# Gated products kept in SBUF instead of PSUM: where a hybrid retention and MLP kernel writes its short-lived intermediates

### What is the reference?

```
p   = modulate(x, shift1, scale1) @ w_in            # one projection, 3072 columns
mix = concat(retention(p), conv_module(p)) @ w_out
x   = layer_norm(alpha * x + gate1 * mix)
h   = squared_relu(modulate(x, shift2, scale2) @ w_ff1)   # 4096 wide
x   = layer_norm(alpha * x + gate2 * (h @ w_ff2))
```

### Which lines change?

Three intermediates that were written in place in their PSUM bank go to buffers in SBUF: the modulated stream (`mod32`, two buffers of 128x512), the gated mixer output (`z_t`, one) and the gated MLP output (`y_t`, two). The bank is released when it has been read: `mod_in` takes the place of `split_in` for TensorE, and `z_read` and `y_read` are now raised by the product; the add has a semaphore or link of its own. ScalarE's `modulate_step` gets a wait for the split of two steps before, and VectorE's product in `share` one for the add of two halves before. No instruction is added to or removed from any engine's arithmetic.

```diff
--- before.py
+++ after.py
@@ -246,7 +246,7 @@
         counts[name] = ret_steps
     for name in "h_done relu_done h_sq h_high h_split".split():
         counts[name] = hidden
-    for name in "y_done y_gated y_read".split():
+    for name in "y_done y_read y_add".split():
         counts[name] = shares
 
     pairs = {"g_st": 8 * ret_steps, "o_st": 8 * ret_steps}
@@ -353,17 +353,20 @@
         dist = inter.rearrange("p (a b) -> p a b", b=P)
         ident_s = o_out[:, 0, :]
 
+        mod32 = carver(YA + 4096, WORK)(2, 512)
         y = carver(YA, WORK)
         rows = y(4, 512)
         gate_row = y(2, 512)
         g_in = y(2, 512)
         cv_in = y(2, 4, P)
         sq = y(512)
+        z_t = y(512)
         ln1_rows = work[:, YA:YA + 2 * D].rearrange("p (a b) -> p a b", b=D)
         y = carver(YA, WORK)
         gate2 = y(2, D)
         relu = y(2, 512)
         y(D)
+        y_t = y(2, 512)
         ada_whole = work[:, YA + 2 * D:YA + 6 * D].rearrange("p (a b) -> p a b", a=2)[:, :, D:2 * D]
         ln2_rows = ada_whole
         ada_first = [plain[:, i * D:(i + 1) * D] for i in range(ADA_PIECES_FIRST)]
@@ -820,7 +823,7 @@
                     ln_source_ready(pe, l, which, t0 + n - 1)
                 nb = 4 if which else 5
                 if j >= nb:
-                    pe.wait_ge(S["split_in"], s0["split_in"] + base + j - nb + 1)
+                    pe.wait_ge(S["mod_in"], s0["mod_in"] + base + j - nb + 1)
                 for i in range(n):
                     mm = nc.tensor.transpose(tr_bank(which, j)[:, i * P:(i + 1) * P], X[:, t0 + i, k * P:(k + 1) * P], ident)
                 mm.then_inc(S["tr_in"], 1)
@@ -1055,9 +1058,10 @@
                 s0, base = BEFORE[l], N_IN0 * which
                 t0, n, k = in_chunks(l, which)[j]
                 act.wait_ge(S["tr_in"], s0["tr_in"] + base + j + 1)
+                if j >= 2:
+                    act.wait_ge(S["split_in"], s0["split_in"] + base + j - 1)
                 cd = cond_of(t0)
-                stream = tr_bank(which, j)[:, 0:n * P]
-                nc.scalar.activation(stream, stream, ACT.Identity,
+                nc.scalar.activation(mod32[:, j % 2, 0:n * P], tr_bank(which, j)[:, 0:n * P], ACT.Identity,
                                      bias=modc[:, 2 * which, cd, k:k + 1], scale=modc[:, 2 * which + 1, cd, k:k + 1]).then_inc(S["mod_in"], 1)
 
             for l in range(DEPTH):
@@ -1400,7 +1404,7 @@
                 s0, base = BEFORE[l], N_IN0 * which
                 t0, n, k = in_chunks(l, which)[j]
                 cols = slice(t0 * P, (t0 + n) * P)
-                m32 = tr_bank(which, j)[:, 0:n * P]
+                m32 = mod32[:, j % 2, 0:n * P]
                 dve.wait_ge(S["mod_in"], s0["mod_in"] + base + j + 1)
                 nc.vector.tensor_copy(x_hi[:, k, cols], m32).then_inc(S["hi_in"], 1)
                 dve.wait_ge(S["hi_in"], s0["hi_in"] + base + j + 1)
@@ -1578,9 +1582,9 @@
                     if j >= 0:
                         dve.wait_ge(S["z_done"], s0["z_done"] + j + 1)
                         dve.wait_ge(S["res_in"][j % 2], s0["res_in"] + 16 * (j // 2 + 1))
-                        z = banks[2 + j % 2][:, :]
-                        link(nc.vector.tensor_tensor(z, z, gate_row[:, cond_of(T[j]), :], ALU.mult))
-                        nc.vector.scalar_tensor_tensor(X[:, T[j], 0:512], X[:, T[j], 0:512], ALPHA, z, ALU.mult, ALU.add).then_inc(S["z_read"], 1)
+                        nc.vector.tensor_tensor(z_t, banks[2 + j % 2][:, :], gate_row[:, cond_of(T[j]), :], ALU.mult).then_inc(S["z_read"], 1)
+                        dve.wait_ge(S["z_read"], s0["z_read"] + j + 1)
+                        link(nc.vector.scalar_tensor_tensor(X[:, T[j], 0:512], X[:, T[j], 0:512], ALPHA, z_t, ALU.mult, ALU.add))
                     j = st - 1
                     if 0 <= j < n:
                         dve.wait_ge(S["mix_hi"], s0["mix_hi"] + j + 1)
@@ -1595,10 +1599,9 @@
                 for st, steps_now in enumerate(beside_ln1(l)):
                     if st < n:
                         dve.wait_ge(S["z_done"], s0["z_done"] + n + st + 1)
-                        z = banks[2 + st % 2][:, :]
-                        link(nc.vector.tensor_tensor(z, z, g_in[:, cond_of(T[st]), :], ALU.mult))
-                        nc.vector.scalar_tensor_tensor(X[:, T[st], 512:D], X[:, T[st], 512:D], ALPHA, z, ALU.mult, ALU.add).then_inc(S["z_read"], 1)
+                        nc.vector.tensor_tensor(z_t, banks[2 + st % 2][:, :], g_in[:, cond_of(T[st]), :], ALU.mult).then_inc(S["z_read"], 1)
                         dve.wait_ge(S["z_read"], s0["z_read"] + n + st + 1)
+                        link(nc.vector.scalar_tensor_tensor(X[:, T[st], 512:D], X[:, T[st], 512:D], ALPHA, z_t, ALU.mult, ALU.add))
                         row_stats(st % 2, T[st], S["ln_var"])
                     if 1 <= st <= n:
                         ln_shift(l, st - 1, "ln")
@@ -1636,12 +1639,13 @@
                             yi = 2 * ti + half
                             hc = slice(half * 512, (half + 1) * 512)
                             dve.wait_ge(S["y_done"], s0["y_done"] + b * YB + (yi + 1))
-                            gated = share_bank(l, yi)[:, :]
-                            nc.vector.tensor_tensor(gated, gated, gate2[:, cond_of(t), hc], ALU.mult).then_inc(S["y_gated"], 1)
-                            dve.wait_ge(S["y_gated"], s0["y_gated"] + b * YB + (yi + 1))
-                            nc.vector.tensor_tensor(X[:, t, hc], X[:, t, hc], gated, ALU.add).then_inc(S["y_read"], 1)
+                            if yi >= 2 or not first:
+                                dve.wait_ge(S["y_add"], s0["y_add"] + b * YB + (yi - 1))
+                            nc.vector.tensor_tensor(y_t[:, yi % 2, :], share_bank(l, yi)[:, :], gate2[:, cond_of(t), hc], ALU.mult).then_inc(S["y_read"], 1)
+                            dve.wait_ge(S["y_read"], s0["y_read"] + b * YB + (yi + 1))
+                            nc.vector.tensor_tensor(X[:, t, hc], X[:, t, hc], y_t[:, yi % 2, :], ALU.add).then_inc(S["y_add"], 1)
                         if last:
-                            dve.wait_ge(S["y_read"], s0["y_read"] + b * YB + 2 * (ti + 1))
+                            dve.wait_ge(S["y_add"], s0["y_add"] + b * YB + 2 * (ti + 1))
                             row_stats(ti % 2, t, S["ln2_var"])
                             if ti >= 1:
                                 ln_shift(l, ti - 1, "ln2")
```

### What does the profiler show before the change?

One profiled execution on the slowest core, in us unless ns is written; L12 is line 12 of the kernel. 1 busy time (PEld: TensorE's weight loads), 2 busy tenths in 40 slices (PEclk: granted clock), 3 DMA queues, 4 the chain that ended last, 5 costly groups with the idle time before them and its releaser, 6 DMA issues.

```text
span 3042.6 us, 37070 instructions
## 1 busy us (share of the span) xinstructions
PE 2756.9 (91%) x13212; PEld 2239.8 (74%) x13212; DVE 2120.3 (70%) x3515; ACT 701.2 (23%) x1400; POOL 1001.1 (33%) x941
## 2 busy tenths in 40 slices
PE   5999899588999999999999599998598999999995
PEld 3777676367788888888887477786476888888884
DVE  4878663677667767767767878772767667766777
ACT  3223233333311111111111333334323111111111
POOL 1244355366111111111112544453553222222225
PEclk8999999699999999999999799999798999999997
DMA  7222322341122222222220211111422111111111
GB/s 237 86 72 73 92 75 72 113 142 31 54 77 76 69 74 78 69 72 80 67 41 19 83 59 59 59 47 32 144 80 63 48 48 48 48 48 48 48 48 55
DMA packets 245111, 215.58 MB, mean 71 GB/s; under 512 B 58336, under 2 KB 201232, under 8 KB 245008
## 3 DMA queue, kind: packets, MB, share of 16 engines
q10 hardware_dynamic: 139776, 117.46, 12.9%
q1 hardware_dynamic: 105232, 96.81, 10.4%
HBM read 191.60 MB, written 22.63 MB: 70 GB/s over the span
## 4 chain that ended last, share of the span: by engine, by line
PE 78%; DVE 11%; POOL 4%; DMA 3%; issue 2%; ACT 2%; SPq 1%; ACTq 0%; POOLq 0%; DVEq 0%
PE bank L519 14%; PE bank L521 13%; PE bank L520 13%; PE bank L977 9%; PE bank L978 9%; PE bank L979 9%; PE bank L852 2%; PE bank L853 1%; PE bank L854 1%; PE bank L587 1%; PE bank L911 1%; PE bank L910 1%; PE bank L894 1%; DMA plain_words<-in_w_ada 1%; PE bank L901 1%
## 5 line engine op out<-in xcount | busy, mean ns | idle before, releaser
L1370 POOL TENSOR_TENSOR w_lo<-raw,w_hi 128x1024 fp32r<-128x1024 f32 x120 | 288.6, 2405 | 1196.0 <-ACT w_hi L1224 1196.0
L977 PE MATMUL bank<-x_hl,w_hi 128*128 128x512 f32 (+1 forms) x1280 | 475.6, 372 | 0.0
L978 PE MATMUL bank<-x_hl,w_hi 128*128 128x512 f32 (+1 forms) x1280 | 472.9, 369 | 0.0
L979 PE MATMUL bank<-x_hl,w_lo 128*128 128x512 f32 (+1 forms) x1280 | 472.7, 369 | 0.0
L519 PE MATMUL bank<-w_hi,h_hi 128*128 128x512 f32 x1152 | 452.3, 393 | 13.6 <-DVE work L1642 13.5
L1620 DVE TENSOR_TENSOR work<-work 128x512 f32<-128x512 f32 (+1 forms) x160 | 146.1, 913 | 436.5 <-ACT work L1215 436.5
L520 PE MATMUL bank<-w_lo,h_hi 128*128 128x512 f32 x1152 | 450.1, 391 | 0.0
L521 PE MATMUL bank<-w_hi,h_lo 128*128 128x512 f32 x1152 | 450.0, 391 | 0.0
L1546 DVE SCALAR_TENSOR_TENSOR bank<-work,bank 128x512 f32<-128x512 f32 (+1 forms) x580 | 407.1, 702 | 18.9
L1642 DVE TENSOR_TENSOR work<-work,bank 128x512 f32<-128x512 f32 x576 | 396.1, 688 | 19.7
L1640 DVE TENSOR_TENSOR bank<-bank,work 128x512 f32<-128x512 f32 x576 | 398.7, 692 | 0.2
(11 more groups left out here) (142 smaller groups left out, 4377.7 us busy)
## 6 DMA issues: line engine op xcount, KB each, us to landing
raw<-in_w_ff ACTq DMA_DIRECT2D x128, 512.0 KB
work<-in_w_ada SPq DMA_DIRECT2D x48, 512.0 KB
raw<-in_w_in ACTq DMA_DIRECT2D x64, 256.0 KB
plain_words<-in_w_ada ACTq DMA_DIRECT2D x64, 256.0 KB
raw<-in_w_in ACTq DMA_DIRECT2D x16, 512.0 KB
plain_words<-in_w_ada SPq DMA_DIRECT2D x16, 512.0 KB, 12.6
raw<-in_w_out ACTq DMA_DIRECT2D x16, 512.0 KB
gate_rows<-work SPq DMA_DIRECT2D x72, 64.0 KB, 1.6
```

The lines of the kernel that those rows point to most:

```text
L977: nc.tensor.matmul(o, slot(mlp_slot(f), 0)[:, wc], x_hi[:, k, cols], start=k == 0, stop=False)
L978: nc.tensor.matmul(o, slot(mlp_slot(f), 0)[:, wc], x_lo[:, k, cols], start=False, stop=False)
L979: mm = nc.tensor.matmul(o, slot(mlp_slot(f), 1)[:, wc], x_hi[:, k, cols], start=False, stop=k == KT - 1)
L1370: nc.gpsimd.tensor_tensor(slot(mlp_slot(sl), 1), raw[:, un % 2, :], slot(mlp_slot(sl), 0).bitcast(F32), ALU.subtract).then_inc(w_ready, 1)
```

### How fast was the old version?

| | |
|---|---|
| time, median of 3 runs | 3047.03 us (3045.7 to 3048.49) |
| the profiled execution | 3045.7 us, its span 3042.6 us |
| TensorE busy (matmuls) | 2756.9 us, 91% of the span |
| VectorE busy | 2120.3 us, 70% |
| ScalarE busy | 701.2 us, 23% |
| GpSimd busy | 1001.1 us, 33% |
| mean granted TensorE clock | 0.949 of full speed |

### Faster or slower?

Slower: a run takes 1.7% more time than it did.

The changed kernel takes 3097.54 us (median of 4 runs, 3092.49 to 3100.95) against 3046.36 us (4 runs, 3044.23 to 3048.49) on the same chip: a ratio of 1.0169, 95% interval 1.0152 to 1.0184, or 51 us slower.

A forecast was written before the change was run, and what follows sets the result against it. The prediction took TensorE as the bound, busy nine tenths of the span, with VectorE 11% of the chain. Terms 0 + 27.9 + 5.9 + 14.6 - 5.0 + 2.1 = +45.5 us on 3045.7 gave 3091, range 3058 to 3122.

The forecast's parts named there:

- the half in LayerNorm 1: LayerNorm 1 beside the splitting: half of the possible blocking cost taken, +14.6 us out of 0 to 29.
- That an operation with two SBUF inputs blocks against GpSimd, and one input in PSUM frees it: VectorE beside GpSimd: whoever starts second waits; 612 adds and 88 splits newly affected, 2.77 us against 0.69.
- The prediction's addition that operations with a single input, in SBUF, are blocked too: VectorE beside GpSimd: SBUF-only single-input operations wait too, from a 128x16 operation blocked for 2.30 us.
- Last blocks, +27.9: Last MLP block of each layer: blocked adds make two tiles take 15.5 us instead of 11.0; +27.9 us.
- the 6.87 for GpSimd's small power: Last odd tile of the last blocks: GpSimd's power comes out at 9.58 instead of 6.87, +2.7 us.
- The rival of light blocking: Only the last blocks suffer, the first add wins its race, casts' gains pay the rest: +15, 3061 us; chance 0.17.
- The mixer's first half, +5.9: Mixer stage: the z add ends 0.59 us later behind GpSimd, for ten tiles over both layers; +5.9 us (0 to 12).
- LayerNorm 1 and the last chunk, +14.6 and -5.0: LayerNorm 1 beside splitting: blocked casts and subtractions, +14.6 us; last chunk of splits: earlier bank release, -5.0 us.
- Ordinary blocks, 0 with a bound of 10: Ordinary MLP blocks: 0.16 us margin covers the blocked adds, cost 0; bound 0.7 us for each of 14 blocks.
- GpSimd's end: Ordinary block of layer 0: GpSimd's operation, waiting for the first add, ends at about 8.2 us after the first matmul.
- Heads of layers, +2.1: Input splits at each layer's head: faster casts, 10.4 us, against blocking by GpSimd's weight splits, 12.5; +2.1 us (-10 to +12).
- the "faster" rival: Blocking does not hit the new operations, only casts and earlier release count: -15 us, 3030; chance 0.06.

The follow-up runs named there:

- e4: The changed kernel, but in each layer's last MLP block the gated half tile stays in its PSUM bank as before: 3067.92 us, ratio 1.0097.
- e8: The kernel before with only the mixer output changed, the z add no longer making VectorE wait for its own end: 3055.22 us, ratio 1.0040.
- e1: The kernel before with only the MLP's product and add changed, gated half tiles going to SBUF: 3072.70 us, ratio 1.0115.
- e2: The kernel before with only the input splits changed to SBUF: 3049.06 us, ratio 1.0029.
- e6: The kernel before with only the last eight split steps of each layer moved to SBUF: 3035.57 us, ratio 0.9980.
- e3: The kernel before with only the mixer's two products and adds of z changed: 3061.42 us, ratio 1.0070.
- e7: e6 with the small LayerNorm shift formed by ScalarE from a negated mean, not by VectorE: 3030.03 us, ratio 0.9953 against the kernel before.

### Why was the prediction right, and where it was not?

The forecast was 3091 us, a sum of +45.5; the medians say +51, the spans +47.6. That the sum is so close owes something to luck: in the spans the mixer came out 10 us dearer than forecast and the projections, for which no term was due, 10 us cheaper, and the half in LayerNorm 1 was a choice between 0 and 29 without a reason.

- **That an operation with two SBUF inputs blocks against GpSimd, and one input in PSUM frees it.** Shown: the add of one PSUM input never exceeded 691 ns, the same add in SBUF reached 2933; e4 undoes it in one place and has the time back. The blocked add ended 0.54 us after GpSimd's operation, 0.55 in the earlier trace rows. The prediction's addition that operations with a single input, in SBUF, are blocked too holds for some: casts (up to 2.56 us) and the 128x16 operation of the earlier trace rows are, the statistics are not (L1416: 72 times at 0.70 us at most, several of them beside a long GpSimd operation). The Trainium skill, "SBUF — State Buffer", section "Who interferes with whom", says that whoever issues second blocks for the whole of the other's instruction, GpSimd no less than VectorE; the trace agrees, with GpSimd's split of 1154.08 at 2.56 us behind an add and 2.41 where none is ahead of it (1150.10 in the same timeline).
- **Last blocks, +27.9.** Measured 28.3: 16.5 of the 17.0 and 11.8. The pair took 15.64 us against 15.5, the mean of its adds 2.08 against 2.0. In the sum, the 6.87 for GpSimd's small power is 7.01 by the earlier trace rows, which would take 0.3 us off the 27.9. The rival of light blocking rested on the first add winning its race; with a gap of 0.10 us it lost.
- **The mixer's first half, +5.9.** This term was mis-sized: the ledger has 15.8. By the distances of the tiles' first statistics, the ten tiles cost 0.70 each, 7.0 where I had 0.59 and 5.9; the missing 0.12 is the moved wait (e8), an edit that I priced at nothing. Left out altogether were the last three z adds of each layer, behind which comes no tile but LayerNorm 1. From the last tile's first statistics to LayerNorm 1's it took 33.31 us instead of 30.50 in layer 0 and 33.80 instead of 30.11 in layer 1, 6.5 together. About 1.2 of these are not the z adds': e1 and e2, which leave the mixer alone, have 31.70 and 31.78 us in layer 0. The other 2.3 us lie in the first three tiles of each layer, which have no z add; there e1 and e2 show 2.2 and 1.9 without touching them.
- **LayerNorm 1 and the last chunk, +14.6 and -5.0.** Measured together 9.1 against 9.6. e6 gives the second by itself: -5.7 in the time, -5.3 in its ledger, against -5.0. With the border at the last chunk's first cast, the changed kernel itself has 10.7 and 4.9 before it, 15.6 against 14.6, and -3.7 and -2.8 behind it. So the first term is 14 to 16 us, near the half of 29 by luck. The splits bring most of it (12.3 alone, in e2), the adds of z the rest (5.9 alone, in e3).
- **Ordinary blocks, 0 with a bound of 10.** Measured 3.8. The step that failed was GpSimd's end: I had it at 8.2 after the block's first matmul, it was 8.36, for it ended 2.26 us after the add that held it up and not about 2.1. The 2.1 came from the earlier trace rows by taking L1435's length of 0.15 off its end, though the blocked L1435 ended only 0.02 us after GpSimd; without that subtraction it would have been 2.20. The 0.16 us were the whole margin. Layer 1, with a bank more, shows 0 as forecast.
- **Heads of layers, +2.1.** About 0.6, inside the scatter; e2 and e4 have 2.0 at layer 1's head.
- **Projections.** No term, rightly, yet -10 in this pair of profiles. Without them the sum would have come out 12 us short (57.6 against 45.5): 10 of them the mixer, 4 the ordinary blocks, less 2 of heads and others.

The table in the Trainium skill, "VectorE: DVE Perf Modes", section on the TRN2 errata, would make an add from SBUF an estimated 65 ns cheaper than one from PSUM. The trace does not agree: 692 ns in the median from SBUF, 689 with one input in PSUM. What the "faster" rival had, the quicker cast, is real (420 against 680 ns in the medians) but counts only where GpSimd is quiet, as e6 shows.

### What carries over to other kernels?

Before moving an intermediate from PSUM to SBUF, ask what the other engine on the shared ports does at that moment: the price of an add with two SBUF inputs was 0.69 us alone and up to 2.9 beside a long GpSimd operation, and it counted where VectorE had no slack (three stages here) and, by 0.27 us a block, where the slack was 0.16 us. Move it where GpSimd is quiet and keep one input in PSUM elsewhere: e6 had the gain of the change without its cost. The further 5.5 us of e7 come from moving another operation. And a margin read from a timeline to a hundredth of a microsecond is no cover: give such a stage a share of its bound, and count the semaphore waits that an edit moves, for one of them was 0.12 us a tile.

### What did the runs show of the hardware?

- A blocked operation ends after the one that blocks it by its own undisturbed length less 0.13 to 0.15 us, in the changed kernel for each of the 99 adds that waited in the MLP (0.14 or 0.15): 0.54 us for the 128x512 add (0.69 alone), 0.29 for the 128x256 subtraction (0.43 alone; 734.69 against 734.40), 0.15 for the 128x256 cast (0.28 alone; 732.08 against 731.93), 1.08 for the 128x1024 product in e7 (1.21 alone; 1659.86 against 1658.78). It holds the other way round: GpSimd's 128x1024 operation, 2.41 alone, ended 2.26 us after the add.
- The block falls on the next operation of a form that can be blocked; the statistics between keep their length. Taking a 128x1 operation out of VectorE's queue (e7) moved it to a 128x1024 one: 1.21 us became 1.98, 1.05 us became nothing.
- A wait of VectorE for its own last operation costs about 0.12 us where the next one could have begun before its end (0.04 after against 0.08 before, e3 and e8).
- The granted clock differed between executions of the same code in the projection stages (0.92 against 0.94 over some 265 us), about 5 us of full clock by the two figures; a ledger by stage shows this, a median hides it.
